# Out-projection of a two-layer hybrid decoder: weight splits placed ahead of squares on POOL, one weight load placed ahead of a modulation load on SP

## The diff under test

Two places. On POOL, in both layers, each `low(l, 16 + q)` is put ahead of the two squares of its q in place of behind them. On SP, in layer 0 only, the weights of unit 17 are loaded before half-unit 17 of the modulation (the sixth of the group that starts at 12) in place of after it.

```diff
                 for u in range(U_OUT, U_UP):
                     if l == 0 and u == U_OUT + 3:
-                        for j in range(AIN, AIN + 6):
+                        for j in range(AIN, AIN + 5):
                             load_out(j)
                     load(l, u, load_cols(l, u, w_out, (u - U_OUT) * 256, 0, KD))
                     if l == 0 and u == U_OUT + 3:
-                        for j in range(AIN + 6, AOUT):
+                        for j in range(AIN + 5, AOUT):
                             load_out(j)
...
                 for q in range(4):
+                    if q < 3:
+                        low(l, 16 + q)
                     for c8 in (2 * q, 2 * q + 1):
                         if c8 < KD - 2:
                             square(KD + 2 * KD * l, 2 * l + 1, c8)
-                    if q < 3:
-                        low(l, 16 + q)
                 low(l, 19)
```

## The computation

```python
D_MODEL, SEQ, DEPTH = 1024, 512, 2
for l in range(DEPTH):
    mod = c_act @ ada_w[l] + ada_b[l]                 # 6 x 1024 modulation values
    sh1, sc1, g1, sh2, sc2, g2 = split(mod, 6)
    h = rms_norm(x, norm1_g[l]) * (1 + sc1) + sh1
    x = x + g1 * token_mixer(h, ..., w_out[l])        # ends with: concatenate([att, hm]) @ w_out
    h = rms_norm(x, norm2_g[l]) * (1 + sc2) + sh2     # needs mean(x * x) over the 1024 channels
    x = x + g2 * conv_ffn(h, ffn_up[l], ..., ffn_down[l])
return rms_norm(x, final_g)
```

## Baseline

| | us |
|---|---|
| median of 3 runs | 1494.6 (1493.36 to 1495.09) |
| the profiled execution, its time | 1491.63 |
| the profiled execution, its span | 1489.5 |
| PE busy | 1437.8 (97%) |
| POOL busy | 648.5 (44%) |
| DVE busy | 607.5 (41%) |
| ACT busy | 514.6 (35%) |
| mean granted clock of PE, share of full speed | 0.991 |

### Its profile

The page is one execution under the profiler, slowest core; times in us unless marked ns, Lnnn a source line. Parts: engine busy times, 40 slices in busy tenths (PEclk is TensorE's granted clock), DMA queues, the critical chain, the costliest instruction groups (busy, mean ns, idle before and its releaser), DMA issues.

```text
span 1489.5 us, 17761 instructions
## 1 busy us (share of the span) xinstructions
PE 1437.8 (97%) x7194; PEld 1186.1 (80%) x7194; DVE 607.5 (41%) x1047; ACT 514.6 (35%) x683; POOL 648.5 (44%) x298
## 2 busy tenths in 40 slices
PE   5799999989999999999999999999999999999998
PEld 5688887877788888888877888787778888888886
DVE  5726356758454444442130563684433121211002
ACT  4312344552333333321132243445424333332112
POOL 0434225233454555444643432343264455554461
PEclk8899999999999999999999999999999999999999
DMA  9632110044266665654332321100022332323221
GB/s 366 193 100 87 57 57 29 1 141 170 80 177 184 195 185 174 193 193 164 124 114 60 114 86 57 57 1 1 29 86 85 91 108 85 113 85 102 90 91 57
DMA packets 185045, 163.19 MB, mean 110 GB/s; under 512 B 16037, under 2 KB 151685, under 8 KB 184965
## 3 DMA queue, kind: packets, MB, share of 16 engines
q1 hardware_dynamic: 183796, 161.83, 34.4%
q10 hardware_dynamic: 1169, 0.25, 0.1%
HBM read 159.96 MB, written 2.10 MB: 109 GB/s over the span
## 4 chain that ended last, share of the span: by engine, by line
PE 81%; issue 6%; DVE 4%; POOL 3%; ACT 3%; POOLq 2%; DMA 1%; DVEq 0%; ACTq 0%; SPq 0%
PE psum L1531 19%; PE psum L1533 18%; PE psum L1532 18%; PE psum L1563 4%; PE psum L1564 4%; PE psum L1566 3%; PE psum L1835 2%; POOL w_lo L555 2%; ACT w_hi L722 1%; PE psum L1572 1%; PE psum L1679 1%; PE psum L1700 1%; PE psum L1497 1%; DVE psum L1052 1%; PE psum L1511 1%
## 5 line engine op out<-in xcount | busy, mean ns | idle before, releaser
L555 POOL TENSOR_TENSOR w_lo<-w_raw,w_hi 128x2048 fp32r<-128x2048 f32 x76 | 350.9, 4617 | 473.4 <-ACT w_hi L722 472.5
L722 ACT ACTIVATE w_hi<-w_raw 128x2048 fp32r<-128x2048 f32 (+2 forms) x104 | 192.9, 1854 | 618.0 <-PE psum L1533 484.4
L1531 PE MATMUL psum<-h_hi,w_hi 128*128 128x512 f32 x928 | 367.1, 396 | 3.1 <-POOL w_lo L555 2.2
L1533 PE MATMUL psum<-h_hi,w_lo 128*128 128x512 f32 x928 | 361.7, 390 | 0.0
L1532 PE MATMUL psum<-h_lo,w_hi 128*128 128x512 f32 x928 | 361.3, 389 | 0.0
L1531 PEld LDWEIGHTS psum<-h_hi,w_hi 128*128 128x128 f32 x928 | 174.4, 188 | 39.6 <-POOL w_lo L555 3.1
L1533 PEld LDWEIGHTS psum<-h_hi,w_lo 128*128 128x128 f32 x928 | 174.2, 188 | 36.9
L1532 PEld LDWEIGHTS psum<-h_lo,w_hi 128*128 128x128 f32 x928 | 174.4, 188 | 34.7
L560 POOL TENSOR_TENSOR w_lo<-w_raw,w_hi 128x1792 fp32r<-128x1792 f32 (+2 forms) x28 | 112.3, 4012 | 143.7 <-ACT w_hi L722 143.7
L1431 DVE SCALAR_TENSOR_TENSOR fy<-psum,par,fy 128x511 f32<-128x511 f32 x44 | 33.0, 750 | 277.9 <-ACT fy L922 277.9
L1531 PE MATMUL psum<-hid_hi,w_hi 128*128 128x512 f32 x352 | 137.9, 392 | 0.0
(11 more groups left out here) (264 smaller groups left out, 1908.9 us busy)
## 6 DMA issues: line engine op xcount, KB each, us to landing
w_raw<-in_ffn_up SPq DMA_DIRECT2D x88, 512.0 KB, 4.9
a_raw<-in_ada_w SPq DMA_DIRECT2D x56, 512.0 KB, 4.5
w_raw<-in_w_in SPq DMA_DIRECT2D x48, 512.0 KB, 4.5
w_raw<-in_ffn_down SPq DMA_DIRECT2D x32, 512.0 KB, 4.4
w_raw<-in_w_out SPq DMA_DIRECT2D x16, 512.0 KB, 4.3
a_raw<-in_ada_w SPq DMA_DIRECT2D x6, 1024.0 KB, 6.6
a_tok<-in_ada_w SPq DMA_DIRECT2D x6, 1024.0 KB, 7.1
w_raw<-in_ffn_down SPq DMA_DIRECT2D x16, 384.0 KB, 3.0
```

Of the source, the lines that this page charges most:

```text
L555: g.tensor_tensor(w_lo[:, slot_of(l, u), :], w_raw[:, slot_of(l, u), :], w_hi[:, u % HI, :].bitcast(F32), ALU.subtract).then_inc(s_lo, 1)
L722: s.activation(w_hi[:, u % HI, 0:n], w_raw[:, r, 0:n], ACT.Copy).then_inc(s_hi, 1)
L1531: m(ps, l_hi, r_hi, start=first, stop=False)
L1533: return m(ps, l_lo, r_hi, start=False, stop=last)
```

## Measured

About level: a run takes 0.36% more time than it did.

| | before | changed kernel |
|---|---|---|
| median of 6 runs each, us | 1492.86 (1491.94 to 1495.09) | 1499.11 (1497.28 to 1502.05) |
| ratio | | 1.0036, 95% interval 1.0024 to 1.0047 |
| the profiled execution: time, span, us | 1491.63, 1489.5 | 1502.05, 1500.1 |
| mean granted clock of PE | 0.991 | 0.986 |

The changed kernel is slower by 0.36% of 1492.9, 5.4 us (3.6 to 7.0); the plain difference of the two medians is 6.3. The two profiled executions lie further apart, 10.6 us in span, and not all of that belongs to the change. Its parts can be read by setting the two traces side by side, matmul for matmul, since PE has the same instructions in both.

A forecast was written before the change was run, and what follows sets the result against it. PE, busy 97% of the span, was taken as the bound. Layer 0 -0.3, layer 1 +3.1 and PE's clock +2.4 gave +5.2 us on the median of 1494.6: 1499.8 us, range 1496.6 to 1502.0.

The forecast's parts named there:

- The loads hide: Layer 0: unit 17's load, issued 14 us before ACT starts on it, and half-unit 17's both stay hidden: 0 us.
- Unit 16 in layer 0: Out-projection: unit 16 starts 2.1 us earlier, but a new wait for DVE leaves 1.04 of 2.4 us.
- Squares in layer 0: Squares of chunks 4 and 5 come late; PE waits 0.64 us before their sum, and layer 0 gains 0.3.
- Squares in layer 1: Squares of chunks 4 and 5 stand behind unit 18's rest; PE waits 3.03 us, and layer 1 loses 3.1.
- The clock: Behind layer 1's wait PE's clock falls in more than half of executions: 5 us low, costing 2.4 us.
- 1.96 us of idle left it at full speed: Layer 0, kernel before: PE's idle at 361.96, waiting for POOL's rest of unit 16, did not lower its clock.
- which I take to hold: Layer 0: the longest stretch, 1.5 us idle and the sum, 2.4 us, was taken to leave PE's clock at full speed.

The follow-up runs named there:

- the load alone: Kernel before with only unit 17's load put ahead of half-unit 17, POOL's order as before: ratio 0.9996, 1493.26 us.
- unit 18 moved alone: Kernel before with only the rest of unit 18 moved ahead of the squares of chunks 4 and 5: ratio 1.0066, 1505.28 us.
- in halves: Whole change, but unit 18's rest made in two halves of 1024 columns, one ahead of the squares of chunks 4 and 5, one behind: ratio 1.0001.
- POOL's order alone: Kernel before with only POOL's order changed, the load as before: ratio 1.0037, 1499.59 us.
- the filled one: Whole change plus 12 unread matmuls on PE in layer 1, filling the gap just ahead of the wait for POOL's squares: ratio 1.0020, 1497.68 us.
- unit 18 put back: Whole change, but unit 18's rest goes back behind the squares of chunks 4 and 5: ratio 0.9998, 1494.66 us.

## Looking back

### Why the prediction was right

The forecast was 1499.8, +5.2 us; measured were 1499.11 and +5.4 by the ratio (+6.3 by the medians), against medians of before of 1494.6 and 1492.86: the time came within 0.7 us in part because the two misses, in the starting point and in the difference, point opposite ways and partly cancel. Step by step:

- **The loads hide: 0.** Shown by the load alone.
- **Unit 16 in layer 0.** Right: it follows unit 15, and 1.39 us of wait for DVE took the place of the gain, where 1.5 was worked out (373.21 less 371.7).
- **Squares in layer 0.** A wait of 0.41 is named, for 0.64 worked out. The two count differently: the next matmul could have started at 385.28, 0.23 behind the last one's start, and the sum started at 385.85, so 0.57 by the prediction's count. What is left of the miss is draining and signalling, taken as 0.2 where the last square's end and the sum stand 0.1 apart (385.75 to 385.85). The net gain is 0.4 for 0.3.
- **Squares in layer 1.** A wait of 2.96 is named (3.1 by the prediction's count), for 3.03, put down to POOL's drain: right, and unit 18 moved alone and in halves show that its rest is the cause.
- **The clock.** The mechanism was right, the term's size only for the median. In the profiled execution the clock stayed low for 10.2 us and cost 4.4, where I took 5 us and 2.4: the reasoning from the start of the program, where it rose 3.5 us after the stream began, failed for this execution and for the one of POOL's order alone. The broken stream behind the wait does not explain it by itself, since behind the same wait in layer 1 of unit 18 moved alone the clock was low for 3.4 us. Over all executions the changed kernel spent 5.1 us more at the low clock than the filled one and was 2.4 us slower, as the sum has it. So 5 us fits the average, but neither of the two executions traced had it: the size was met in part by luck.
- **"1.96 us of idle left it at full speed", and 2.4 us in layer 0 "which I take to hold".** Both failed. One profile of the kernel before, in which it held, was taken for what always happens. Other executions show the clock fall behind the same wait of 1.96 and behind the wait of 1.4 with its sum. It did not change the sign, since the kernel before had such a wait too.

### What to carry to other kernels

When work is moved ahead on an engine's queue, ask of each moved piece when its own input comes. Units 16 and 17 moved into free time of POOL, but unit 18 could not start before PE had finished unit 16, and everything behind it was delayed by that wait and its 4.6 us, including squares whose sum PE needed 9 us later. Where PE waits a few microseconds inside a stream of matmuls, price the clock too, and look at several executions: a wait that was harmless in one profile was not in another.

### What was not expected of the hardware

- The clock fell to 1.2 GHz behind idle of PE much shorter than the 3 us of layer 1: behind 1.96 us (at 364.5, unit 18 moved alone; one of the three profiles with that wait), behind 1.4 us followed by eight one-column matmuls (at 376.5, unit 18 put back, and 376.8, gap in layer 1 filled; two of six), and behind a wait of 1.61 us for ACT in layer 1's input projection (at 803.2, unit 18 put back; four of the thirteen profiles, all of which have that wait). Each of these lasted 3.4 us. In the other profiles it did not fall there.
- How long it stayed low differed: 3.4 us at each of these places, where full matmuls followed without a break; behind the waits for the squares, where partial sums and the norm's chain follow, 10.2 us three times (layer 1 of the changed kernel and of POOL's order alone, layer 0 of unit 18 moved alone) and 3.4 once (layer 1 of unit 18 moved alone). What decides between the two stays open.
- Twelve matmuls that nobody reads, put in front of a wait in which the engine would have been idle, gave back 2.4 us by the ratios and 5.1 us of low clock, the sum behind the wait coming no earlier.
- Among executions of one and the same kernel the time follows the mean granted clock: 1492.5 us at 0.991, 1498.2 at 0.987. So the clocks of all executions say something on kernels whose times differ by 2 us, also where only one execution was traced.
